# Halves of a tile side by side in one run of columns, and the sum of the own tokens' squares on VectorE

## The chip, the cores and the metric

The program runs on the 8 cores of one Trainium2 chip. The time of a run is the device time of its slowest core in microseconds (us). The kernel before took 303.94 us in the median of 3 runs (303.7 to 305.37).

## The reference, cut to what matters

One trunk layer on a prompt of 2048 tokens and on 8 sequences of 4 new tokens. Everything begins with an RMS normalisation and one input projection, whose columns feed a latent attention, a pooling branch, a convolution branch and gates:

```python
h = rms_norm(x, p['norm_pre'])          # x * rsqrt(mean(x*x) + EPS) * gain
z = h @ p['w_in']
c_q, c_kv, k_r, u_pool, u_conv, gate = jnp.split(z, SPLIT_AT, axis=-1)
```

Every core needs the latents `c_kv` and rotary keys `k_r` (160 columns of `w_in`) of all 2048 prompt tokens and of its own 4 new ones. The other columns it needs for its own 256 prompt tokens, 128 tokens ahead of them (the halo) and the 4 new ones: 388 tokens, held with the channels on the partitions, as `xo` in 8 blocks of 128 channels. Both parts need the sum of the squares of each token. The root is applied after the products.

## The kernel before, in words

float32 precision is reached with float32r products: each operand is split into a rounded part ("hi") and the rest ("lo"), and three of the four products are added.

Stage 1 walks over 17 places, place 0 for the 4 new tokens and places 1 to 16 for the 16 tiles of 128 prompt tokens. A tile comes in as 8 blocks (`kc`) of 128 channels by 128 tokens. For a tile:
- SP loads it (L241). ACT writes its hi part into `xT` (`tile_hi`, L464), VectorE its lo part (`tile_lo`, L559). `xT` holds two tiles. Each tile has a plane of 8 x 128 columns for hi, followed by one for lo.
- TensorE (`tile`) makes three matmuls for each of the 8 blocks: L387 (lo times the hi weights, 160 columns; L391 for block 0), L388 (hi times hi and lo, 256 columns, the token-by-token products whose diagonal holds the sums of squares) and L389 (hi times both halves of the weights, 320 columns).
- VectorE picks the diagonal (`sum_squares`, L570); ACT and VectorE take the latents out of PSUM (L473, L575), ACT squares them (L480).
- Once for four tiles (a quad) follow small steps: the roots and the rotation on POOL (L312, L326 to L330), the latents on VectorE (L583), the keys on ACT (`three_keys`, L505), stores on SP (L258 to L266), and TensorE turns the latents (L434) and then the keys (L438), which ACT and VectorE copy out (L490, L492, L590, L593).

The own tokens are worked in between, one block of 128 channels for a step. ACT writes the hi part (L511, from step 6), VectorE the lo part one step later (L613), ACT squares the block in place one step after that (L516, from step 8). POOL adds block 1 to 7 into block 0 (`own_squares`, L337), at steps 9 to 15, counting `xo_sum`. In steps 15 and 16 ACT and VectorE also split two slabs of weights (L540, L617); this counts `wq_lo`. A slab is 128 columns of the big weight, 512 KB.

The order on each engine is written out by hand in the list `steps`. SP goes through the same list. At step 16 it issues `load_query_weights`: it waits until `xo_sum` is 7, since the loads (L255: 1024, 256 and 130 KB) go where the squares lay. Behind it stand the stores of a quad, and then the loads of slabs 4 and 5 (L244, waiting for `wq_lo` 1 and 2). After tile 16 TensorE sums over the partitions (L403), makes the two query products (48 matmuls, L663), turns quad 3 (L434, L438), makes the pooling product (24 x 324 columns), turns quad 4, and makes the first convolution product (24 x 388 columns). ACT splits slabs 2, 3 and 4 (L656) before it takes tile 16's latents out and before the keys of quads 3 and 4; VectorE has the same order (L651). Then stage 1 ends with all engines meeting, and the next stage begins with L877.

Of the kernel before, what the change touches and what calls it, by code (L numbers as in the profile page):

```python
# [19 lines left out]
F32R = mybir.dt.float32r  # L20
BF16 = mybir.dt.bfloat16
I32 = mybir.dt.int32
ACT = mybir.ActivationFunctionType
# [52 lines left out]
def f32(ap):  # L76
    return ap.bitcast(F32)
# [39 lines left out]
def stage1(nc, a, k):  # L117

    ctx = ExitStack()
    with ctx:  # L120
        def sb(name, shape, dt=F32):
            return ctx.enter_context(nc.sbuf_tensor(name, shape, dt))
# [7 lines left out]
        xr = k["tile_place"]  # L130

        own_pair, junk_x = sb("own_pair", [P, 2, P]), sb("junk_x", [P, 2, P], BF16)
        xT = sb("xT", [P, 2, 2, KC, P], F32R)
        wkv = sb("wkv", [P, KC, 2, KV_COLS], F32R)
        wkv_raw = ring[:, :, :, :].rearrange("p s k n -> p (s k n)")[:, 0:KC * KV_COLS].rearrange("p (k n) -> p k n", k=KC)
        junk = sb("junk", [P, KV_RANK], BF16)
# [67 lines left out]
        def z_of(p, part):  # L204

            return Z[p % 4][0:rows_of(p), part * KV_COLS:(part + 1) * KV_COLS]
# [27 lines left out]
        with nc.Block() as block:  # L234
# [69 lines left out]
            @block.gpsimd  # L304
            def _(pool):
                for t, v in ((k["half"][:, :], -0.5), (ones[:, :], 1.0), (k["avg"][:, :], 1.0 / CONV_W),
                             (k["aT"][:, :, STRIPS, :], 0.0), (k["uT"][:, :, STRIPS, :], 0.0)):
                    pool.memset(t, v).then_inc(s["prep"], 1)
                pool.wait_ge(s["prep"], 5)

                def power(dst, src, done):
                    pool.tensor_tensor(dst, src, k["half"][0:src.shape[0], :].broadcast_to(list(src.shape)), ALU.pow).then_inc(done, 1)  # L312

                def rope(q):
                    n, rows = len(places_of(q)), rows_of(places_of(q)[0])
                    pool.wait_ge(s["z"], upto(q))
                    if q == 0:
                        pool.wait_ge(s["consts"], 32)
                    else:

                        pool.wait_ge(s["kr3"], q)
                    x1, x2 = (zt[0:rows, q % 2, 0:n, KV_RANK + o:KV_RANK + o + HALF] for o in (0, HALF))
                    t0 = tile_of(places_of(q)[0])
                    cos, sin = (cst[0:rows, t0:t0 + n, o:o + HALF] for o in (0, HALF))
                    for j, (x, t) in enumerate(((x1, cos), (x2, sin), (x1, sin), (x2, cos))):
                        pool.tensor_tensor(rope4[0:rows, j, 0:n, :], x, t, ALU.mult).then_inc(s["rope"], 1)  # L326
                    pool.wait_ge(s["rope"], 4 * q + 4)
                    r = [rope4[0:rows, j, 0:n, :] for j in range(4)]
                    pool.tensor_tensor(kr[0:rows, 0:n, 0:HALF], r[0], r[1], ALU.subtract)
                    pool.tensor_tensor(kr[0:rows, 0:n, HALF:ROPE], r[2], r[3], ALU.add).then_inc(s["kr"], 1)  # L330

                def own_squares(kc):

                    pool.wait_ge(s["xo_sq"], kc + 1)
                    if kc > 1:
                        pool.wait_ge(s["xo_sum"], kc - 1)
                    pool.tensor_tensor(xo[:, 0, :], xo[:, 0, :], xo[:, kc, :], ALU.add).then_inc(s["xo_sum"], 1)  # L337

                pool.wait_ge(s["idt"], 16)
                for m in range(2):  # L340
                    pool.tensor_scalar(own_pair[:, m, :], ident[:, :], (m + 1) / D_MODEL, None, ALU.mult).then_inc(s["own_pair"], 1)
                for step, n in steps:
                    if step == "X":
                        if XO_AT + 3 <= n < XO_AT + KC + 2:
                            own_squares(n - XO_AT - 2)
                    elif step == "OWN":
                        pool.wait_ge(s["mean_x"], 1)
                        power(k["root_x"][:, :], k["mean_x"][:, :], k["rx_done"])
                    elif step == "E2":

                        p = places_of(n)
                        c, rows = slice(p[0], p[-1] + 1), rows_of(p[0])
                        pool.wait_ge(s["sk"], n + 1)
                        power(rk[0:rows, c], ssk[0:rows, c], s["rk"])
                        power(rx[0:rows, c], ssx[0:rows, c], s["rk"])
                        rope(n)
                pool.wait_ge(s["x_lo"], PLACES)
                pool.wait_ge(s["idx"], 1)
                gather(pool, a, k, 0, 1)

            @block.tensor
            def _(pe):
                def keep_clock(count):

                    for _ in range(count):
                        pe.matmul(L[:, 0:P], k["avg"][:, :], k["avg"][:, :], start=True, stop=True)

                def tile(p):
                    rows = rows_of(p)
                    if p == 0:  # L370
                        pe.wait_ge(s["prep"], 5)
                        keep_clock(WARM_START)
                    if p >= 2:

                        pe.wait_ge(s["sumsq"], p - 1)
                    if p >= 4:

                        pe.wait_ge(s["z"], p - 3)
                    both = Z[p % 4][0:rows, 0:2 * KV_COLS]

                    pairs = R[p % 2][0:rows, 0:2 * P].rearrange("p (i n) -> p i n", i=2)[:, :, 0:rows]
                    pe.wait_ge(s["x_lo"], p + 1)
                    for kc in range(KC):
                        if p == 0:
                            pe.wait_ge(s["wkv_lo"], kc + 1)
                        if kc:
                            pe.matmul(z_of(p, 0), xT[:, p % 2, 1, kc, 0:rows], wkv[:, kc, 0, :], start=False, stop=False)  # L387
                        pe.matmul(pairs, xT[:, p % 2, 0, kc, 0:rows], xT[:, p % 2, :, kc, 0:rows], start=(kc == 0), stop=(kc == KC - 1))  # L388
                        last = pe.matmul(both, xT[:, p % 2, 0, kc, 0:rows], wkv[:, kc, :, :].rearrange("p i n -> p (i n)"), start=(kc == 0), stop=(kc == KC - 1))  # L389
                        if kc == 0:  # L390
                            pe.matmul(z_of(p, 0), xT[:, p % 2, 1, kc, 0:rows], wkv[:, kc, 0, :], start=False, stop=False)  # L391
                        if p == 0:
                            keep_clock(1)
                    last.then_inc(s["kv_done"], 1)
                    if p == 0:
                        keep_clock(WARM_TILE)
# [57 lines left out]
            def _(act):  # L454
# [4 lines left out]
                def tile_hi(p):  # L459
                    rows = rows_of(p)  # L460
                    act.wait_ge(x_ld[place_of(p)], 16 * landings(p))
                    if p >= 2:
                        act.wait_ge(s["kv_done"], p - 1)
                    act.activation(xT[:, p % 2, 0, :, 0:rows], xr_of(p), ACT.Copy).then_inc(s["x_hi"], 1)  # L464

                def copy_z(p):
                    q = quad_of(p)
# [87 lines left out]
            def _(dve):  # L555
                def tile_lo(p):
                    rows = rows_of(p)
                    dve.wait_ge(s["x_hi"], p + 1)
                    dve.tensor_tensor(xT[:, p % 2, 1, :, 0:rows], xr_of(p), f32(xT[:, p % 2, 0, :, 0:rows]), ALU.subtract).then_inc(s["x_lo"], 1)  # L559

                def sum_squares(p):
                    rows = rows_of(p)
                    if p == 0:
                        dve.wait_ge(s["own_pair"], 2)
                    else:

                        dve.wait_ge(s["sumsq"], p)
                    dve.wait_ge(s["kv_done"], p + 1)
                    src, pick, out = (v[:, :, 0:rows] for v in (R[p % 2][0:rows, 0:2 * P].rearrange("p (i n) -> p i n", i=2), own_pair[0:rows, :, :], junk_x[0:rows, :, :]))
                    dve.scalar_tensor_tensor(out, src, 1.0, pick, ALU.mult, ALU.mult, accum_out=ssx[0:rows, p:p + 1]).then_inc(s["sumsq"], 1)  # L570

                def add_z(p):
                    q = quad_of(p)
# [28 lines left out]
                for step, n in steps:  # L602
                    if step == "X":
# [6 lines left out]
                        if XO_AT < n <= XO_AT + KC:  # L610
                            kc = n - XO_AT - 1
                            dve.wait_ge(s["xo_hi"], kc + 1)
                            dve.scalar_tensor_tensor(xo2[:, 1, kc, :], xo[:, kc, :], cols_of(cols, "g_pre")[:, kc:kc + 1], f32(xo2[:, 0, kc, :]), ALU.mult, ALU.subtract).then_inc(s["xo_lo"], 1)  # L613
                        if n >= WQ_AT:
                            b = n - WQ_AT
                            dve.wait_ge(s["wq_hi"], b + 1)
                            dve.tensor_tensor(wq[:, b, 1, :, :], ring[:, b, :, :], f32(wq[:, b, 0, :, :]), ALU.subtract).then_inc(s["wq_lo"], 1)  # L617
# [1245 lines left out]
```

## Time and profile before

| | value |
|---|---|
| median of 3 runs | 303.94 us |
| time of the profiled execution | 302.94 us |
| its span on core 6, the slowest | 301.4 us |
| spans of cores 0, 2, 4, 6 | 300.8, 301.1, 299.6, 301.4 us |
| spans of cores 1, 3, 5, 7 | 294.7, 296.4, 295.0, 294.7 us |
| TensorE busy / weight loads busy | 274.4 us (91%) / 242.8 us (81%) |
| VectorE / ACT / POOL busy | 197.3 us (65%) / 143.5 us (48%) / 63.5 us (21%) |

The span runs from the first to the last instruction of one core. Busy time of TensorE is not time at its peak: matmuls overlap and their ends are modelled, so the distance from one start to the next says more than a duration. The even cores are 5 to 7 us longer than the odd ones, and the slowest core sets the time. Stage 1 fills the first 93 us.

### The profile page before, as it was taken

The numbers are of one execution on the slowest core, as the hardware profiler recorded it, in microseconds if no ns is written. First come the engines' busy times: TensorE is split into PE (matmuls) and PEld (weight loads), VectorE is DVE, ScalarE is ACT, GpSimd is POOL, SyncE is SP. The second block draws the span as 40 slices with busy tenths as digits, with TensorE's granted clock in tenths as the row PEclk, the third lists the DMA queues.
The fourth block names the chain that finished last, engine by engine and source line by source line (L and its number), as shares of the span: only waits on it lengthen the run. The fifth ranks groups of instructions, "written<-read, shape, count | busy, mean of one in ns | idle before, by whom it ended". The sixth has DMA issues, their size and how long they took to land. (4 is left out here: it accounts for less than half of the span.)

```text
span 301.4 us, 6061 instructions; the slowest of 8 cores (294.7 to 301.4 us)
## 1 busy us (share of the span) xinstructions
PE 274.4 (91%) x1820; PEld 242.8 (81%) x1826; DVE 197.3 (65%) x428; ACT 143.5 (48%) x325; POOL 63.5 (21%) x92
## 2 busy tenths in 40 slices
PE   7799989899879999998999999999999999889970
PEld 7699989799768998887986777687777888679960
DVE  1355789998523777946667579799898723366515
ACT  3426786874524353464617543553444542463310
POOL 1014085838342600000008400000000001001223
PEclk9799999999979999999999999999999999999995
DMA  5978868709134960465424000000000000083004
GB/s 142 299 253 247 234 202 235 231 25 344 52 86 120 310 218 2 102 166 133 151 52 138 1 2 1 0 2 0 3 0 1 2 0 0 3 301 121 0 2 142
DMA packets 21583, 32.59 MB, mean 108 GB/s; under 512 B 9452, under 2 KB 14704, under 8 KB 21424
## 3 DMA queue, kind: packets, MB, share of 16 engines
q1 hardware_dynamic: 20384, 30.43, 33.4%
q0 software_dynamic: 448, 1.31, 1.7%
q10 hardware_dynamic: 720, 0.46, 0.5%
q8 instruction: 16, 0.26, 0.4%
q14 instruction: 15, 0.12, 0.1%
HBM read 28.94 MB, written 2.47 MB: 104 GB/s over the span
## 5 line engine op out<-in xcount | busy, mean ns | idle before, releaser
L663 PE MATMUL ps<-xo,ws 128*128 128x260 f32 (+2 forms) x336 | 51.9, 312 | 0.2 <-DVE ws L651 0.2
L663 PEld LDWEIGHTS ps<-xo,ws 128*128 128x128 f32 x336 | 48.9, 193 | 1.2 <-issue 1.1
L388 PE MATMUL ps<-xT 128*128 128x256 f32 (+1 forms) x136 | 42.4, 313 | 3.0 <-DVE xT L559 3.0
L1322 PE MATMUL ps<-probT,lat 128*128 128x256 f32 x160 | 41.2, 383 | 1.6 <-DVE probT L1437 1.1
L389 PE MATMUL ps<-wkv,xT 128*128 128x320 f32 (+1 forms) x136 | 42.2, 312 | 0.0
L1322 PEld LDWEIGHTS ps<-probT,lat 128*128 128x128 f32 x160 | 27.8, 190 | 6.4 <-issue 3.9
L387 PE MATMUL ps<-wkv,xT 128*128 128x160 f32 (+1 forms) x119 | 29.7, 249 | 2.0 <-DVE wkv L601 2.0
L683 DVE TENSOR_REDUCE mx<-ps 128x1 f32<-128x512 f32 x40 | 26.9, 687 | 6.7 <-PE ps L675 4.3
L710 DVE SCALAR_TENSOR_TENSOR y<-aT,cols,y 128x320 f32<-128x320 f32 x60 | 29.7, 543 | 0.0
L388 PEld LDWEIGHTS ps<-xT 128*128 128x128 f32 (+1 forms) x136 | 24.9, 183 | 4.2 <-issue 3.8
L651 DVE TENSOR_TENSOR ws<-ring,ws 128x1024 fp32r<-128x1024 f32 x14 | 17.3, 1240 | 16.0 <-ACT ws L656 15.7
L1385 ACT ACTIVATE probT<-ps 128x512 f32<-128x512 f32 x20 | 12.0, 598 | 31.8 <-PE ps L1310 31.8
L697 ACT ACTIVATE prob<-ps,nm 128x512 f32<-128x512 f32 x38 | 25.6, 690 | 2.6 <-DVE nm L692 2.6
L389 PEld LDWEIGHTS ps<-wkv,xT 128*128 128x128 f32 (+1 forms) x136 | 25.3, 186 | 0.0
L1589 PEld LDWEIGHTS ps<-mixed,out_w 128*128 128x128 f32 x192 | 23.1, 188 | 0.4 <-issue 0.4
L387 PEld LDWEIGHTS ps<-wkv,xT 128*128 128x128 f32 (+1 forms) x119 | 21.8, 183 | 2.1 <-issue 2.1
L1589 PE MATMUL ps<-mixed,out_w 128*128 128x260 f32 x192 | 23.4, 283 | 0.0
L1310 PE MATMUL ps<-ident,prob 128*128 128x128 f32 x160 | 22.8, 273 | 0.2
L1310 PEld LDWEIGHTS ps<-ident,prob 128*128 128x128 f32 x160 | 19.3, 141 | 3.7 <-issue 1.0
L1437 DVE COPY probT<-ps 128x512 f32<-128x512 f32 x20 | 13.8, 689 | 11.5 <-PE ps L1310 11.0
L672 PE MATMUL ps<-latT,qa 128*128 128x512 f32 x40 | 17.8, 444 | 1.1 <-ACT own_place L697 0.7
L656 ACT ACTIVATE ws<-ring 128x1024 fp32r<-128x1024 f32 x14 | 14.5, 1047 | 8.8 <-DMA ring<-in_slabs 5.6
(222 smaller groups left out, 498.5 us busy)
## 6 DMA issues: line engine op xcount, KB each, us to landing
ring<-in_slabs SPq DMA_DIRECT2D x24, 512.0 KB, 4.7
tile_place<-in_xT SPq DMA_DIRECT2D x12, 512.0 KB, 5.6
ring<-in_xT SPq DMA_DIRECT2D x4, 512.0 KB, 7.8
own_place<-in_xo SPq DMA_DIRECT2D x4, 388.0 KB, 5.8
xres<-in_xo SPq DMA_DIRECT2D x1, 1040.0 KB, 5.8
out_ckv_p<-lat SPq DMA_DIRECT2D x4, 256.0 KB
own_place<-in_w_uq SPq DMA_DIRECT2D x1, 1024.0 KB, 7.0
qst<-qr SPq DMA_DIRECT2D x24, 32.0 KB, 2.6
```

Source lines behind the costliest of these rows:

```text
L387: pe.matmul(z_of(p, 0), xT[:, p % 2, 1, kc, 0:rows], wkv[:, kc, 0, :], start=False, stop=False)
L388: pe.matmul(pairs, xT[:, p % 2, 0, kc, 0:rows], xT[:, p % 2, :, kc, 0:rows], start=(kc == 0), stop=(kc == KC - 1))
L389: last = pe.matmul(both, xT[:, p % 2, 0, kc, 0:rows], wkv[:, kc, :, :].rearrange("p i n -> p (i n)"), start=(kc == 0), stop=(kc == KC - 1))
L651: eng.tensor_tensor(ws[place][:, 1, :, :], raw, f32(ws[place][:, 0, :, :]), ALU.subtract).then_inc(s["slab_lo"], 1)
L663: last = pe.matmul(out, w[:, pw, kc, :], x(px, kc), start=(kc == 0 and m == 0), stop=(kc == KC - 1 and m == 2))
L672: pe.matmul(bank[:, :], q_hi, k["latT"][:, 0, keys], start=True, stop=False)
L683: dve.reduce_max(dst, src, AXX).then_inc(k["mx_done"], 1)
L697: act.activation(dst, bank[:, :], ACT.Exp, bias=k["nm"][:, n, 1:2], accum_out=k["dsum"][:, n, j:j + 1]).then_inc(k["exp"], 1)
L710: dve.scalar_tensor_tensor(y[:, c, :, :], src, tap, y[:, c, :, :], ALU.mult, ALU.add).then_inc(k["conv"], 1)
L1310: last = pe.transpose(TB[fill_no[x] % 2][:, at:at + P], prob[:, (2 * i + e) % 4, kt * P:(kt + 1) * P], ident[:, :])
L1322: last = pe.matmul(OB[:, 0:2 * P], lat[:, kt, :], probT[:, fill_no[x] % 4, at:at + 2 * P], start=(kt == 0), stop=(kt == top))
L1589: last = pe.matmul(OB[m % 2][:, 0:NO], ws[m % SPLITS][:, pw, kc, :], mixed2[:, px, kc, :], start=(q == 0 and t == 0), stop=(q == KC - 1 an ...
```

## The change: what it does

`xT` is laid out as block by half instead of half by block: within a tile the 128 hi columns of a block are followed by its 128 lo columns. The 256 columns that L388 streams become one run instead of two runs 1024 columns apart, and its output is written as one run too. ACT and VectorE write their halves as 8 runs of 128 columns instead of one of 1024. Place 0 keeps its form. All instructions, their sizes and their number stay.

`own_squares` moves from POOL to VectorE. It stands behind the lo part of an own block, and one step later: at steps 10 to 16 instead of 9 to 15, and ahead of the slab split of its step.

```diff
-        xT = sb("xT", [P, 2, 2, KC, P], F32R)
+        xT = sb("xT", [P, 2, KC, 2, P], F32R)
...
                 for step, n in steps:
-                    if step == "X":
-                        if XO_AT + 3 <= n < XO_AT + KC + 2:
-                            own_squares(n - XO_AT - 2)
-                    elif step == "OWN":
+                    if step == "OWN":
...
+                def halves(p, kc):
+
+                    return xT[:, p % 2, kc, :, :].rearrange("p i n -> p (i n)") if p else xT[:, 0, kc, :, 0:DEC]
...
-                    pairs = R[p % 2][0:rows, 0:2 * P].rearrange("p (i n) -> p i n", i=2)[:, :, 0:rows]
+                    pairs = R[p % 2][0:rows, 0:2 * P] if p else R[0][0:DEC, 0:2 * P].rearrange("p (i n) -> p i n", i=2)[:, :, 0:DEC]
...
-                        pe.matmul(pairs, xT[:, p % 2, 0, kc, 0:rows], xT[:, p % 2, :, kc, 0:rows], start=(kc == 0), stop=(kc == KC - 1))
+                        pe.matmul(pairs, xT[:, p % 2, kc, 0, 0:rows], halves(p, kc), start=(kc == 0), stop=(kc == KC - 1))
...
-                    act.activation(xT[:, p % 2, 0, :, 0:rows], xr_of(p), ACT.Copy).then_inc(s["x_hi"], 1)
+                    act.activation(xT[:, p % 2, :, 0, 0:rows], xr_of(p), ACT.Copy).then_inc(s["x_hi"], 1)
...
+                def own_squares(kc):
+
+                    dve.wait_ge(s["xo_sq"], kc + 1)
+                    if kc > 1:
+                        dve.wait_ge(s["xo_sum"], kc - 1)
+                    dve.tensor_tensor(xo[:, 0, :], xo[:, 0, :], xo[:, kc, :], ALU.add).then_inc(s["xo_sum"], 1)
...
+                        if XO_AT + 4 <= n < XO_AT + KC + 3:
+                            own_squares(n - XO_AT - 3)
                         if n >= WQ_AT:
```

## Rows read from the trace of the kernel before

**Rows 1.** The timeline of TensorE on core 6 (start, us, line, operation), 71 to 94 us.
```profile
71.52 6.00 PE L663 MATMUL ps<-xo,qa 128*128 128x260 f32 x48
...
79.30 0.61 PE L438 MATMUL ps<-ident,kr 128*96 128x128 f32 x4 [1.34 <-ACT kr L505]
...
86.15 0.61 PE L438 MATMUL ps<-ident,kr 128*96 128x128 f32 x4 [1.99 <-ACT kr L505]
86.52 6.06 PE L663 MATMUL ps<-xo,ws 128*128 128x388 f32 x24
```

**Rows 2.** The timeline of ACT on core 6, 70 to 86 us.
```profile
76.56 1.06 ACT L656 ACTIVATE ws<-ring 128x1024 fp32r<-128x1024 f32 x1 [5.59 <-DMA ring<-in_slabs]
...
78.00 1.16 ACT L505 ACTIVATE kr<-kr,y 128x96 f32<-128x96 f32 x4
...
84.83 1.17 ACT L505 ACTIVATE kr<-kr,y 128x96 f32<-128x96 f32 x4 [3.79 <-POOL kr L330]
```

**Rows 3.** The timeline of SP's queue on core 6, 60 to 70 us.
```profile
64.36 0.35 SPq L255 DMA_DIRECT2D own_place<-in_w_uq  x1
...
68.12 1.92 SPq L244 DMA_DIRECT2D ring<-in_slabs  x2
```

**Rows 4.** The timeline of POOL on core 6: the first and last of five rows.
```profile
43.20 2.98 POOL L337 TENSOR_TENSOR own_place<-own_place 128x388 f32<-128x388 f32 x2
...
62.53 1.76 POOL L337 TENSOR_TENSOR own_place<-own_place 128x388 f32<-128x388 f32 x1 [1.25 <-ACT own_place L516]
```

**Rows 5.** Engines by stretch on core 6: busy us, granted clock, DMA share, GB/s.
```profile
43.00:58.00 15.00, 13.31 (x106) 12.90 (x105) 14.93 (x29) 12.25 (x33) 10.52 (x13) 1.00 0.81 239
```

**Rows 6.** Matmuls and weight loads (PEld) on core 6, from the start to the end of tile 15.
```profile
63.66 0.28 PE L388 MATMUL ps<-xT 128*128 128x256 f32 x1
...
63.78 0.31 PE L389 MATMUL ps<-wkv,xT 128*128 128x320 f32 x1
...
64.00 0.27 PE L387 MATMUL ps<-wkv,xT 128*128 128x160 f32 x1
64.03 0.19 PEld L388 LDWEIGHTS ps<-xT 128*128 128x128 f32 x1
64.11 0.32 PE L388 MATMUL ps<-xT 128*128 128x256 f32 x1
64.14 0.19 PEld L389 LDWEIGHTS ps<-wkv,xT 128*128 128x128 f32 x1
64.26 0.31 PE L389 MATMUL ps<-wkv,xT 128*128 128x320 f32 x1
...
66.52 0.31 PE L389 MATMUL ps<-wkv,xT 128*128 128x320 f32 x1
```

**Rows 7.** Groups by line and shape, 90 to 200 us: ACT, several runs and one run.
```profile
L968 ACT ACTIVATE qa<-ps 128x256 fp32r<-128x256 f32 x8 | 2.9, 409 | 0.0
...
L964 ACT ACTIVATE qr<-qr 128x256 fp32r<-128x256 f32 x2 | 0.8, 417 | 5.2 <-DVE qr L1040 5.2
```

**Rows 8.** The timeline of VectorE on core 6, 43 to 66 us.
```profile
43.32 1.98 DVE L559 TENSOR_TENSOR xT<-tile_place,xT 128x1024 fp32r<-128x1024 f32 x1
...
47.10 1.21 DVE L559 TENSOR_TENSOR xT<-tile_place,xT 128x1024 fp32r<-128x1024 f32 x1
48.24 1.38 DVE L613 SCALAR_TENSOR_TENSOR xo<-own_place,cols,xo 128x388 fp32r<-128x388 f32 x1
...
55.94 0.68 DVE L613 SCALAR_TENSOR_TENSOR xo<-own_place,cols,xo 128x388 fp32r<-128x388 f32 x1
...
65.94 1.21 DVE L559 TENSOR_TENSOR xT<-tile_place,xT 128x1024 fp32r<-128x1024 f32 x1
```

**Rows 9.** One line's instructions on core 6: durations in ns, minimum, median, maximum.
```profile
L1058 DVE TENSOR_TENSOR sgr<-sg,rb x2: 552/554/556, 102.8 to 109.9; 128x388 f32<-128x388 f32 x2
```

**Rows 10.** The timeline of TensorE on core 2.
```profile
87.26 4.50 PE L663 MATMUL ps<-xo,ws 128*128 128x388 f32 x24
```

**Rows 11.** TensorE by stretch on core 6: busy us, granted clock.
```profile
88.00:90.00 2.00, 2.00 (x8) 0.50 0.95 262
```

More of the change, by code:

```diff
@@ L330, in rope @@
                     pool.tensor_tensor(kr[0:rows, 0:n, HALF:ROPE], r[2], r[3], ALU.add).then_inc(s["kr"], 1)
[L332 to L337, printed above, removed]
                 pool.wait_ge(s["idt"], 16)
@@ L386, in tile @@
                         if kc:
-                            pe.matmul(z_of(p, 0), xT[:, p % 2, 1, kc, 0:rows], wkv[:, kc, 0, :], start=False, stop=False)
-                        pe.matmul(pairs, xT[:, p % 2, 0, kc, 0:rows], xT[:, p % 2, :, kc, 0:rows], start=(kc == 0), stop=(kc == KC - 1))
-                        last = pe.matmul(both, xT[:, p % 2, 0, kc, 0:rows], wkv[:, kc, :, :].rearrange("p i n -> p (i n)"), start=(kc == 0), stop=(kc == KC - 1))
+                            pe.matmul(z_of(p, 0), xT[:, p % 2, kc, 1, 0:rows], wkv[:, kc, 0, :], start=False, stop=False)
+                        pe.matmul(pairs, xT[:, p % 2, kc, 0, 0:rows], halves(p, kc), start=(kc == 0), stop=(kc == KC - 1))
+                        last = pe.matmul(both, xT[:, p % 2, kc, 0, 0:rows], wkv[:, kc, :, :].rearrange("p i n -> p (i n)"), start=(kc == 0), stop=(kc == KC - 1))
                         if kc == 0:
-                            pe.matmul(z_of(p, 0), xT[:, p % 2, 1, kc, 0:rows], wkv[:, kc, 0, :], start=False, stop=False)
+                            pe.matmul(z_of(p, 0), xT[:, p % 2, kc, 1, 0:rows], wkv[:, kc, 0, :], start=False, stop=False)
                         if p == 0:
@@ L558, in tile_lo @@
                     dve.wait_ge(s["x_hi"], p + 1)
-                    dve.tensor_tensor(xT[:, p % 2, 1, :, 0:rows], xr_of(p), f32(xT[:, p % 2, 0, :, 0:rows]), ALU.subtract).then_inc(s["x_lo"], 1)
+                    dve.tensor_tensor(xT[:, p % 2, :, 1, 0:rows], xr_of(p), f32(xT[:, p % 2, :, 0, 0:rows]), ALU.subtract).then_inc(s["x_lo"], 1)
                 def sum_squares(p):
```

## The prediction

> **What bounds the kernel now.** I read the spans of the cores first: the even ones are the long ones, so I follow core 6, the slowest. The timeline of TensorE comes next. The reader is to see there that up to tile 16 it runs with few gaps, and that between tile 16 and the meeting at 93 us it stands still twice for the same reason, the keys that ACT makes: 1.34 us ahead of 79.30 and 1.99 us ahead of 86.15 [rows 1]. Then I follow that wait backwards through ACT. It stood idle for 5.59 us until a slab landed at 76.56, and from there it goes on without a break: split of slab 4, what tile 16 left, keys of quad 3 at 78.00; the second keys wait for POOL at 84.83, and POOL in its turn for sums that ACT and VectorE could only make after the same split [rows 2]. So the convolution product starts at 86.52, 10.0 us behind the landing of slab 4, whatever TensorE does before. The landing is bound by SP: query weights issued at 64.36, slabs behind them at 68.12 and landing 8.4 us later [rows 2, 3]. And SP's issue at 64.36 is released by the last own sum on POOL, which ends at 62.53 + 1.76 = 64.29 [rows 4]. This is the chain to watch: **last own sum, query weights, slab 4, keys, convolution product**. Last I read the stretch from 43 to 58 us: VectorE is busy 14.93 of 15.00 us, so there it and not TensorE paces the tiles [rows 5].
>
> **Part 1, the layout.** What a shorter pair matmul could give: in a block L388 starts 0.11 us behind L387, and L389 0.15 behind L388 (64.00, 64.11, 64.26) [rows 6]. A one-run product of 260 columns takes 6.00 / 48 = 0.125 us [rows 1], so the 0.15 looks like a price for two runs. But at the start of a tile, where L388 follows a 320-column matmul, the same two-run form goes to L389 in 63.78 - 63.66 = 0.12 us [rows 6], what 0.125 makes for 256 columns. So two runs cost nothing there. What is slow is the place behind L387: its 160 columns are shorter than the loading of the next weights. Loads of L388 and L389 start 0.11 us apart, and the matmul L389 starts 0.12 us behind its own load (64.14 to 64.26) [rows 6]. The new layout leaves the loads alone. I take 0 for this part. The other end is 0.15 - 0.12 = 0.03 us, or 0.035 with the unrounded pitch, for 7 blocks of 16 tiles: 112 x 0.035 = 3.9 us. The 0.12 row is the same instruction with the same operands, so it is the nearest, and it says 0.
>
> The Trainium skill, "TensorE: Matmul & The Clock Gate", section "LDWEIGHTS", says that a weight load costs its columns divided by 1.2 in ns, 107 ns for 128 columns. By that rule the load of L389 is as long as a clean stream of 256 columns and the edit returns 0; by reading the pitch as a price for the two runs it would return 3.9 us. The rows' 0.11 us from load to load agrees with the rule.
>
> The writes: ACT and VectorE now write 8 runs. On ACT, 256 columns in several runs took 409 ns and in one run 417 ns [rows 7]. I take 0; at most 0.05 us an instruction, 0.1 us on each tile's way.
>
> **Part 2, the sums leave POOL.** Seven VectorE instructions are stretched while an L337 runs: two L559 (1.98 against 1.21 us), four L613 (1.38 against 0.68) and one L617 (as L559, with as many elements); one of either kind and its unstretched like stand in [rows 8]. That is 3 x 0.77 + 4 x 0.70 = 5.1 us of waiting that VectorE loses. On POOL nothing is gained: behind its sums stand the roots and rotations, and the one that the end waits for comes after 80 us.
>
> The Trainium skill, "SBUF — State Buffer", section "SBUF: two separate sides", says that the port pair shared by VectorE and GpSimd is held exclusively for a whole instruction. If all seven POOL sums of some 1.1 us blocked in full, 7.7 us would be freed and the last own sum would be limited by TensorE's pace alone, at the lower end below; the rows show 5.1, and the sum goes by them.
>
> **Part 3, the sums arrive on VectorE.** The nearest instruction, an addition-like TENSOR_TENSOR of 128x388 in SBUF, takes 554 ns [rows 9]. Starts in a busy queue are 0.07 to 0.08 us closer than durations (L559: 1.21 us, next start after 1.14 [rows 8]), so one costs 0.48 us, seven 3.4 us. No new wait opens: the squares that it needs were made a step before.
>
> Where is VectorE at tile 16? From 43.32 to 65.94 are 22.62 us for six tiles [rows 8]. Without 5.1 and with six sums (2.9) it is 20.4, 3.40 us a tile, so L559 of tile 16 would start at 63.7. TensorE needs 66.52 + 0.15 - 63.66 = 3.0 us a tile [rows 6] and twice some 0.8 us for the turning (my estimate for two overlapping groups like the 0.61 of [rows 1]): 3.3 on average. The two paces are so close, and the heavy steps so unevenly spread, that each will wait for the other a few times. I take 64.2 (1.7 us earlier than before), with 63.7 and 64.7 as ends. Behind it come L559 (1.14) and the seventh own sum (0.55): it ends at 65.9. Before, the sum ended at 64.29. **The release of the query weights comes 1.6 us later, although VectorE is 1.7 us ahead**, because it now stands in step 16, behind a tile, and not in step 15 on an engine of its own. I take 1.5, ends 1.1 and 2.1.
>
> **The sum.** SP's queue behind the wait (three loads, two stores, slabs 4 and 5) is as long as before; `wq_lo` comes at about 67.0 and holds nothing. So slab 4 lands at about 78.1 and the convolution product starts at 88.0. TensorE reaches the keys of quad 3 some 1.3 us sooner and stands 1.34 + 1.3 + 1.5 = 4.1 us there. The rest of the kernel starts from the meeting and is moved as a whole. 302.94 of the profiled execution + 1.5 = 304.4; the median of the runs shown is 1.0 above that execution, so **305.4 us**, with 304.6 and 306.2 for the ends of the delay, the writes' 0.1 us inside them.
>
> The clock is a term of its own. On core 6 the convolution product took 6.06 us for 24 matmuls [rows 1], on core 2 4.50 for the same [rows 10]; from 88 to 90 us core 6 was granted 0.50, the 1.2 GHz level [rows 11], after TensorE had stood for 1.99 us. So such a stretch costs 1.5 us. It can come again (nothing changes), come to core 2 or twice (up to +1.5), or fall under the pooling product, which has 2 us of cover (down to -1.5).
>
> **The rivals.**
> - *The two runs do cost.* One mechanism, in L388 behind L387, 0.035 us each. For: 0.15 us against 0.125. Against: the 0.12 us at the start of a tile. Tiles 1 to 9 would bring tile 10 forward by up to 63 x 0.035 = 2.2 us, all of it early enough to move the own sums; the chain then comes 0.7 us sooner, 303.2. If TensorE keeps all 3.9 us to tile 16, 303.94 + 1.5 - 3.9 = 301.5, faster. It decides from 0.014 us a matmul on, where 112 of them make up for the 1.5.
> - *The transfer does not follow its issue.* If slab 4 lands when the memory lets it (the odd cores read at the same time), the delay is hidden and TensorE's 1.3 to 1.7 us count: 302.3. For: the landing takes 8.4 us for 0.5 MB. Against: the query weights, 1.4 MB, and the stores stand ahead of the slabs in the same queue, so the backlog begins with the issue.
> - *The clock stretch moves under cover.* The 4.1 us of standing now lies ahead of the pooling product; if the slow stretch falls there and not in the convolution product, 303.9.
> - *The clock falls once more.* Longer standing, and core 2 is hit as well: 306.9.
>
> **How the numbers follow.** My forecast 0.46; two runs 0.18 (half of it below 302.4); transfer 0.08; stretch under cover 0.14; stretch once more 0.14. A measurement tells about 0.5%, 1.5 us, from no change; that is just the size of the forecast, so its case falls half on either side of 305.46. Faster: 0.09 + 0.08 = 0.17. Slower: 0.23 + 0.14 = 0.37. The rest, 0.46, is within. The range from 302.3 to 307.0 leaves out the fast half of the first rival and the tails of the transfer and of the last; the likeliest case's own is 304.6 to 306.2.
>
> **What would show it.** In the changed trace: L388 to L389 still 0.15 us apart behind L387 and 0.12 at a tile's start (if 0.12 everywhere, part 1 is wrong); no L559, L613 or L617 above 1.3, 0.7, 1.3 us (part 2); seven additions of 0.55 us, the last ending at 65.9 (part 3); L255 at 65.9 on core 6; ACT's L656 released by the slab near 78.1; TensorE standing about 4 us ahead of L438 near 81; the stage's last product from 88.0. Wrong if L255 is issued before 64.4, or if the landing stays at 76.6.

## The result and the profile after

The changed kernel takes 305.04 us in the median of 20 runs (303.34 to 306.25), the kernel before 303.69 us in 20 runs beside it (301.44 to 305.37). The ratio is 1.0045, with a 95% interval from 1.0029 to 1.0062: slower by 1.35 us in the medians, where 1.5 was forecast. The changed kernel was measured a second time, against its own runs of before, and gave 1.0040 (1.0020 to 1.0060). Executions more than 1.5% above the fastest of their kernel, or with one die over 1% longer than the other at a lower granted clock (the longest took 331 us), are left out of all ratios.

The profiled execution of the changed kernel took 305.02 us; its spans are 303.3, 303.4, 300.4, 303.3, 300.4, 298.9, 302.5 and 300.9 us. I read core 6 again. The line numbers have moved: L553 is the lo part (before L559), L571 the own sum (L337), L614 the own lo part (L613), L620 the slab split (L617), L381 to L385 the three matmuls of a block (L387 to L391), L428 and L432 the turning (L434, L438), L499 the keys (L505), L659 and L666 split and slab product (L656, L663).

TensorE behind tile 16 (start, us, line, operation), the answer to [rows 1]:

```profile
69.57 5.99 PE L666 MATMUL ps<-xo,qa 128*128 128x260 f32 x48
75.40 0.60 PE L428 MATMUL ps<-ident,lat 128*128 128x128 f32 x4
79.54 1.06 PE L432 MATMUL ps<-ident,kr 128*96 128x128 f32 x4 [3.54 <-ACT kr L499]
80.25 5.94 PE L666 MATMUL ps<-xo,ws 128*128 128x324 f32 x24
...
86.82 4.53 PE L666 MATMUL ps<-xo,ws 128*128 128x388 f32 x24
```

TensorE reached the query products sooner, 69.57 instead of 71.52 us by the clock of the core (0.6 us sooner if one counts from tile 10, as below), and stands 3.54 us ahead of quad 3's keys instead of 1.34. The second stop, 1.99 us before, is gone, because the pooling product between the two has become 5.94 us long: the slow clock fell there. The windows of the same core show it, with a granted clock of 0.50, the 1.2 GHz level, from 82 to 84 us (busy us of TensorE and of its weight loads, VectorE, ACT, POOL, then granted clock, DMA share, GB/s):

```profile
43.00:58.00 15.00, 13.43 (x104) 13.02 (x104) 14.28 (x34) 11.26 (x30) 5.46 (x8) 1.00 0.80 230
...
82.00:84.00 2.00, 2.00 (x9) 2.00 (x9) 1.58 (x5) 0.00 (x0) 2.00 (x5) 0.50 0.04 5
```

In the first of them VectorE has 14.28 us of work against 14.93 in [rows 5], with five more instructions. SP's queue and ACT, the answers to [rows 3] and [rows 2]:

```profile
65.24 0.35 SPq L255 DMA_DIRECT2D own_place<-in_w_uq  x1
...
68.78 1.59 SPq L244 DMA_DIRECT2D ring<-in_slabs  x2
```

```profile
76.80 1.06 ACT L659 ACTIVATE ws<-ring 128x1024 fp32r<-128x1024 f32 x1 [7.81 <-DMA ring<-in_slabs]
78.23 1.16 ACT L499 ACTIVATE kr<-kr,y 128x96 f32<-128x96 f32 x4
...
85.07 1.17 ACT L499 ACTIVATE kr<-kr,y 128x96 f32<-128x96 f32 x4 [3.78 <-POOL kr L330]
```

And VectorE, the answer to [rows 8] and, with the own sums now here, to [rows 4]:

```profile
41.95 1.21 DVE L553 TENSOR_TENSOR xT<-tile_place,xT 128x1024 fp32r<-128x1024 f32 x1
43.09 0.61 DVE L614 SCALAR_TENSOR_TENSOR xo<-own_place,cols,xo 128x388 fp32r<-128x388 f32 x1
43.63 0.55 DVE L571 TENSOR_TENSOR own_place<-own_place 128x388 f32<-128x388 f32 x1
...
60.08 1.23 DVE L553 TENSOR_TENSOR xT<-tile_place,xT 128x1024 fp32r<-128x1024 f32 x1 [0.46 <-ACT xT L458]
...
63.47 1.22 DVE L553 TENSOR_TENSOR xT<-tile_place,xT 128x1024 fp32r<-128x1024 f32 x1
64.61 0.56 DVE L571 TENSOR_TENSOR own_place<-own_place 128x388 f32<-128x388 f32 x1
```

L553 of tile 10 took 1.98 us before and takes 1.21 now, the own lo part behind it 0.61 instead of 1.38, and the own sum 0.55. The last own sum ends at 65.17, and the query weights leave at 65.24.

These clock times mislead if they are compared straight. The first tiles arrive at other times in each execution and on each core: tile 10's lo part began at 40.8 to 44.4 us in the profile before and at 41.4 to 43.8 in this one. So from here on I count from the start of tile 10's lo part on the same core ("T10"). The table has the means of the eight cores of one profiled execution each, worked out from the same four rows of every core:

| us behind T10, mean of 8 cores | tile 16's lo part | query weights issued | convolution product starts | next stage starts (L880) |
|---|---|---|---|---|
| before | 22.61 | 21.03 | 41.74 | 47.35 |
| after | 21.33 | 23.10 | 43.59 | 49.11 |
| after, second profile | 21.15 | 22.92 | 43.44 | 48.69 |

VectorE is 1.28 us ahead at tile 16, the query weights leave 2.07 us later, the convolution product starts 1.85 us later, the next stage 1.76 us later. TensorE arrives at quad 3's keys 0.72 us sooner (33.82 instead of 34.54) and stands there for 2.47 us in the mean instead of 0.52. What happens ahead of tile 10 does not show in such distances.

Behind the release the cores part, and the means hide it. Before, all eight issued the query weights 21.02 to 21.04 us behind T10, but ACT began the split of slab 4 at 30.24 us behind T10 on core 1 and at 33.62 on core 0, and the convolution product started between 40.18 and 43.73. SP and ACT of the kernel before on core 0 (T10 at 42.49), then on core 1 (T10 at 41.08):

```profile
63.53 0.35 SPq L255 DMA_DIRECT2D own_place<-in_w_uq  x1
76.11 1.06 ACT L656 ACTIVATE ws<-ring 128x1024 fp32r<-128x1024 f32 x1 [5.97 <-DMA ring<-in_slabs]
```

```profile
62.11 0.35 SPq L255 DMA_DIRECT2D own_place<-in_w_uq  x1
71.32 1.07 ACT L656 ACTIVATE ws<-ring 128x1024 fp32r<-128x1024 f32 x1 [2.60 <-DMA ring<-in_slabs]
```

In each pair of neighbouring cores (0 and 1, 2 and 3, and so on) the one whose tile 10 starts later by its own clock also splits slab 4 later behind T10, by 1.1 to 3.4 us. Before, these were the even cores, the long ones. Over the nine profiles with the old order of SP, those of the experiments included, it holds for 31 of 36 pairs, and in four of the other five the two are less than 0.25 us apart at tile 10. That neighbours share something on the way of the slab is an inference; no run moved one core alone. The spread also says how far such a mean can be trusted: the layout alone (below) has the release of before and differs from it by 0.44 us at the convolution product and 0.67 at the next stage.

### The profile page after: what moved, and what is told of

Its sections match the earlier page's. It is cut to its first block and busy times, and to the rows that moved or that the text cites. A ratio compares the mean times of both kernels' runs of the same rounds, so it can differ in the third digit from the quotient of the medians.

```text
span 303.4 us, 6067 instructions; the slowest of 8 cores (298.9 to 303.4 us)
## 1 busy us (share of the span) xinstructions
PE 274.5 (90%) x1826; PEld 242.7 (80%) x1826; DVE 195.6 (64%) x435; ACT 143.6 (47%) x325; POOL 53.8 (18%) x85
## 3 DMA queue, kind: packets, MB, share of 16 engines
HBM read 28.94 MB, written 2.47 MB: 104 GB/s over the span
## 5 line engine op out<-in xcount | busy, mean ns | idle before, releaser
L666 PE MATMUL ps<-xo,ws 128*128 128x260 f32 (+2 forms) x336 | 51.9, 312 | 0.2 <-DVE ws L654 0.2
L666 PEld LDWEIGHTS ps<-xo,ws 128*128 128x128 f32 x336 | 48.9, 193 | 1.3 <-issue 1.2
L381 PE MATMUL ps<-wkv,xT 128*128 128x160 f32 (+1 forms) x119 | 29.3, 246 | 0.2 <-DVE wkv L602 0.2
L1313 PE MATMUL ps<-ident,prob 128*128 128x128 f32 x160 | 22.8, 273 | 0.0
L381 PEld LDWEIGHTS ps<-wkv,xT 128*128 128x128 f32 (+1 forms) x119 | 21.7, 182 | 0.4 <-issue 0.4
L659 ACT ACTIVATE ws<-ring 128x1024 fp32r<-128x1024 f32 x14 | 14.6, 1048 | 11.3 <-DMA ring<-in_slabs 8.0
```

Of the source, the lines that this page charges most:

```text
L381: pe.matmul(z_of(p, 0), xT[:, p % 2, kc, 1, 0:rows], wkv[:, kc, 0, :], start=False, stop=False)
L666: last = pe.matmul(out, w[:, pw, kc, :], x(px, kc), start=(kc == 0 and m == 0), stop=(kc == KC - 1 and m == 2))
L1313: last = pe.transpose(TB[fill_no[x] % 2][:, at:at + P], prob[:, (2 * i + e) % 4, kt * P:(kt + 1) * P], ident[:, :])
```

## The experiments

Theory A was the chain of the prediction: last own sum, query weights, slab 4, keys, convolution product. The rivals are named in the expectations. The ratio is always to the kernel before on the same chip. The table of means goes on:

| us behind T10, mean of 8 cores | tile 16 | query weights | convolution product | next stage | ratio (95%) |
|---|---|---|---|---|---|
| layout only | 22.62 | 21.04 | 42.18 | 48.02 | 0.9996 (0.9957 to 1.0034) |
| own sums only | 21.24 | 23.00 | 43.81 | 49.17 | 1.0058 (1.0025 to 1.0091) |
| before, late release | 22.62 | 23.91 | 44.59 | 50.27 | 1.0079 (1.0048 to 1.0110) |
| last own sum in step 15 | 21.69, 21.53 | 21.20, 21.03 | 42.09, 41.62 | 48.02, 47.69 | 1.0026 (0.9994 to 1.0058), 0.9999 (0.9973 to 1.0025) |
| one column on POOL | 20.60 | 18.70 | 39.60 | 45.07 | 0.9901 (0.9867 to 0.9935) |
| before, slabs first | 22.82 | 25.73 | 40.46 | 45.80 | 0.9929 (0.9894 to 0.9963) |
| after, slabs first | 21.17, 21.91, 21.29 | 24.55, 25.30, 24.68 | 39.27, 40.04, 39.42 | 44.40, 45.48, 44.59 | 0.9886, 0.9893, 0.9890 (the last: 0.9855 to 0.9924) |
| the same, two places for keys | 21.05 | 24.44 | 39.18 | 44.42 | 0.9884 (0.9829 to 0.9939) |

### The layout alone

```diff
-        xT = sb("xT", [P, 2, 2, KC, P], F32R)
+        xT = sb("xT", [P, 2, KC, 2, P], F32R)
...
-                        pe.matmul(pairs, xT[:, p % 2, 0, kc, 0:rows], xT[:, p % 2, :, kc, 0:rows], start=(kc == 0), stop=(kc == KC - 1))
+                        pe.matmul(pairs, xT[:, p % 2, kc, 0, 0:rows], halves(p, kc), start=(kc == 0), stop=(kc == KC - 1))
```

> Only the layout of xT changes; the own sums stay on POOL. Theory A (the query weights are released later, and slab 4 behind them): nothing of the loss is left, 1.000 of before within 0.3%; L388 to L389 stay 0.15 us apart behind L387; seven VectorE instructions are stretched by 0.7 us again. Rival B (writing and reading the new layout costs or gives something by itself): a ratio of at least 1.003 or at most 0.997.

Measured: 0.9996 (0.9957 to 1.0034). Seven VectorE instructions are stretched again, to 1.98 to 2.00 and 1.38 us. TensorE on core 6, around the start of a tile, in the new layout (L391 to L395 are the block's matmuls here):

```profile
63.00 0.28 PE L392 MATMUL ps<-xT 128*128 128x256 f32 x1
63.12 0.31 PE L393 MATMUL ps<-wkv,xT 128*128 128x320 f32 x1
...
63.33 0.28 PE L391 MATMUL ps<-wkv,xT 128*128 128x160 f32 x1
63.45 0.32 PE L392 MATMUL ps<-xT 128*128 128x256 f32 x1
63.60 0.31 PE L393 MATMUL ps<-wkv,xT 128*128 128x320 f32 x1
```

One run of 256 columns goes on to the next matmul in 0.12 us at a tile's start and in 0.15 us behind the 160-column one, as two runs did in [rows 6]. So the layout neither gives nor costs anything that shows, for TensorE or for the writes: ACT's hi part takes 1051 ns in the mean (1053 before), VectorE's unstretched lo part 1.21 to 1.23 us as before. That the wait behind L387 is for the next weights was read from [rows 6] and fits; no run varied the loads themselves.

### The own sums alone

```diff
-                    pool.tensor_tensor(xo[:, 0, :], xo[:, 0, :], xo[:, kc, :], ALU.add).then_inc(s["xo_sum"], 1)
+                    dve.tensor_tensor(xo[:, 0, :], xo[:, 0, :], xo[:, kc, :], ALU.add).then_inc(s["xo_sum"], 1)
...
+                        if XO_AT + 4 <= n < XO_AT + KC + 3:
+                            own_squares(n - XO_AT - 3)
```

> The old layout with the own sums on VectorE. Theory A: the whole loss, ratio 1.0045 (1.003 to 1.006); the query weights are issued 1.8 us later, counted from the start of tile 10's lo part, than before; TensorE stands 3 to 4 us ahead of quad 3's keys on most cores. Rival B (layout): no more than 1.001.

Measured: 1.0058 (1.0025 to 1.0091), the whole loss, with the release at 22.8 to 23.5 us behind T10 on every core. The stop ahead of quad 3's keys was 1.6 to 4.9 us; only three cores lie within the 3 to 4 that I had written.

### Nothing but a later release

```diff
                     sp.wait_ge(s["xo_sum"], KC - 1)
+                    sp.wait_ge(s["x_lo"], PLACES)
```

> The kernel before, whose query weights also wait until VectorE has split tile 16 (L559 of step 16 ended at 67.15 us, where the last own sum ended at 64.29). Nothing else changes. Theory A: the release comes 2.8 us later and so does all that follows, ratio 1.007 (1.004 to 1.010). Rival C (the release is hidden): 1.000.

Measured: 1.0079. All engines do what they did before; only SP waits, 2.88 us longer, and the convolution product starts 2.85 us later. This takes the chain by itself: in the mean of the cores, about a microsecond at the release is a microsecond at the product. That the two agree to 0.03 us is chance; against the layout alone, whose release is that of before, the product is 2.41 us later. On core 6:

```profile
66.38 0.35 SPq L256 DMA_DIRECT2D own_place<-in_w_uq  x1
...
70.72 1.46 SPq L244 DMA_DIRECT2D ring<-in_slabs  x2
```

```profile
77.23 1.06 ACT L657 ACTIVATE ws<-ring 128x1024 fp32r<-128x1024 f32 x1 [7.11 <-DMA ring<-in_slabs]
```

T10 is 42.48 there, so the weights left 23.90 us behind it; in the profile before, T10 was 43.32 and they left at 64.36, 21.04 behind [rows 3].

### The last own sum one step sooner, still on VectorE

```diff
-                        if XO_AT + 4 <= n < XO_AT + KC + 3:
+                        if XO_AT + 4 <= n < XO_AT + KC + 2:
                             own_squares(n - XO_AT - 3)
...
+                        if n == XO_AT + KC + 1:
+                            own_squares(KC - 1)
```

> The changed kernel, but the last own sum stands in step 15, behind that step's slab split, instead of in step 16. SP's order is the old one. Theory A: the query weights are issued 21.0 to 21.3 us behind the start of tile 10's lo part (22.8 in the changed kernel, 21.0 before), and the loss is gone: ratio 0.999 (0.996 to 1.002). Rival E (any own sum on VectorE costs, wherever it stands): 1.003 or more.

Measured: 1.0026 (0.9994 to 1.0058), with the release at 21.2 us; this left both theories standing, so I ran it again beside the changed kernel.

> The last own sum in step 15 once more, since its first ratio, 1.0026 with 0.9994 to 1.0058, leaves both theories standing. Theory A: below the changed kernel by 0.003 to 0.005, ratio 0.998 to 1.002. Rival E (any own sum on VectorE costs): like the changed kernel within 0.001.

> The changed kernel itself once more, on one chip with the next one. Theory A: ratio 1.0045 (1.002 to 1.007); from the start of tile 10's lo part to the issue of the query weights 22.8 to 23.4 us, to the convolution product's start 43.6 us in the mean of the cores. It also asks what the stores at the end cost: where the two cores of a pair make their last addition within 1 us of each other, 6 to 7 us lie between it and the span's end; where they are 3 us or more apart, 3 to 4.5 us.

Measured: 0.9999 (0.9973 to 1.0025) against 1.0040 (1.0020 to 1.0060) for the changed kernel on the same chip. The intervals still overlap, by 0.0005, and the order is that of theory A. VectorE on core 6 in steps 15 and 16 of the second of these runs (T10 at 46.78), and SP:

```profile
65.51 0.55 DVE L571 TENSOR_TENSOR own_place<-own_place 128x388 f32<-128x388 f32 x1
...
67.12 0.55 DVE L571 TENSOR_TENSOR own_place<-own_place 128x388 f32<-128x388 f32 x1
...
68.24 1.21 DVE L553 TENSOR_TENSOR xT<-tile_place,xT 128x1024 fp32r<-128x1024 f32 x1
```

```profile
67.74 0.35 SPq L255 DMA_DIRECT2D own_place<-in_w_uq  x1
```

With the last of the seven sums ahead of tile 16's lo part, the release is back at 21.20 and 21.03 us and the convolution product at 42.09 and 41.62, and no loss can be told from the noise. So the loss lay in the place of one 0.55 us instruction. It also shows that being 0.9 and 1.1 us ahead at tile 16 brought nothing here, since the release was where it had been before.

### What the sums on POOL cost VectorE

```diff
-                    pool.tensor_tensor(xo[:, 0, :], xo[:, 0, :], xo[:, kc, :], ALU.add).then_inc(s["xo_sum"], 1)
+                    pool.tensor_tensor(xo[:, 0, 0:1], xo[:, 0, 0:1], xo[:, kc, 0:1], ALU.add).then_inc(s["xo_sum"], 1)
```

> The kernel before, whose own sums on POOL add only 1 column of the 388; the other 387 are left out. It prices what the sums on POOL cost VectorE. Theory A: no VectorE instruction is stretched by 0.7 us any more; from tile 10's to tile 16's lo part 20.1 us (19.8 to 20.6) instead of 22.6, since TensorE's pace of 3.3 us a tile then binds and not all of the 5.1 us comes back; the query weights go out 2.5 us sooner and the ratio is 0.992. Rival (the stretching has another cause than the shared reads with POOL): 22.6 and 1.000.

Measured: 0.9901 (0.9867 to 0.9935). VectorE's groups on core 6, 43 to 71 us (busy, mean ns of one, idle time before them and its releaser), first in the kernel before, then in this one:

```profile
L559 DVE TENSOR_TENSOR xT<-tile_place,xT 128x1024 fp32r<-128x1024 f32 x7 | 10.0, 1435 | 0.0
L613 DVE SCALAR_TENSOR_TENSOR xo<-own_place,cols,xo 128x388 fp32r<-128x388 f32 x5 | 6.2, 1240 | 0.0
```

```profile
L559 DVE TENSOR_TENSOR xT<-tile_place,xT 128x1024 fp32r<-128x1024 f32 x7 | 8.7, 1243 | 2.2 <-ACT xT L464 2.2
L613 DVE SCALAR_TENSOR_TENSOR xo<-own_place,cols,xo 128x388 fp32r<-128x388 f32 x5 | 3.1, 626 | 0.0
```

The means fell from 1435 and 1240 to 1243 and 626 ns, and VectorE now waits 2.2 us for ACT. So the stretching was the work of POOL's additions over 388 columns; whether by their reads or their writes, this run does not part. Tile 16's lo part came 20.6 us behind T10 instead of 22.61, 0.5 later than the 20.1 that I had written: of 5.1 us that VectorE was freed of, 2.0 came back. Most of the rest went into VectorE's waits for ACT, and ACT in its turn waited for TensorE and, for 1.3 us on core 6, for the store of the keys. The release came 2.33 us sooner; that it is more than 2.0 fits POOL's last addition, which takes 0.76 us on core 6 instead of 1.76.

### Slabs 4 and 5 ahead of the query weights

```diff
-                        if n == PLACES - 1:
-                            load_query_weights()
...
                             sp.wait_ge(s["wq_lo"], m + 1)
                             load_slab(m + SLOTS)
+                        load_query_weights()
```

> The changed kernel, but SP issues slabs 4 and 5 ahead of the query weights, which go behind them in step OWN, some 3 us later than now; they are needed only near 108 us. Theory A: slab 4 then lands 3 to 5 us behind its own issue and no longer depends on the last own sum; both stops of TensorE ahead of the keys shrink or go; the convolution product starts 4 to 6 us sooner than in the changed kernel, and the ratio to before is 0.985 (0.975 to 0.992). Rival C (the landing is set by what the memory gives, or the loss lies in the stores at the end): the ratio stays above 0.997.

> The kernel before with only SP's order changed: slabs 4 and 5 ahead of the query weights. Theory A: the chain through the last own sum is cut here too, so most of the gain is here: ratio 0.992 (0.987 to 0.997). It stays behind the changed kernel with the same order by the 1.6 us that VectorE is ahead at tile 16 there: 0.005 between the two. Rival D (leaving POOL never helped VectorE anything that counts): the two are alike within 0.001.

> The changed kernel with slabs 4 and 5 first once more, beside the kernel before with that order on the same chip. Theory A: ratio 0.987, and the convolution product starts 39.2 us behind the start of tile 10's lo part on every core. Rival D: as e5.

> The changed kernel with slabs 4 and 5 first, beside the kernel with two places for the keys on the same chip: ratio 0.989 (0.985 to 0.993), from tile 10's to tile 16's lo part 21.0 to 22.6 us by core, where ACT's wait for the store of the keys is the longer the later the core is.

Measured: 0.9886 (0.9826 to 0.9947), 0.9893 (0.9848 to 0.9938) and 0.9890 for the changed kernel with this order, 0.9929 for the kernel before with it. TensorE, SP and ACT of the first, on core 6, where T10 is 46.55:

```profile
79.89 0.60 PE L431 MATMUL ps<-ident,kr 128*96 128x128 f32 x4
80.25 3.80 PE L665 MATMUL ps<-xo,ws 128*128 128x324 f32 x24
...
85.33 0.61 PE L431 MATMUL ps<-ident,kr 128*96 128x128 f32 x4 [0.84 <-ACT kr L498]
85.70 4.52 PE L665 MATMUL ps<-xo,ws 128*128 128x388 f32 x24
```

```profile
67.02 3.84 SPq L244 DMA_DIRECT2D ring<-in_slabs  x2
70.97 0.37 SPq L255 DMA_DIRECT2D own_place<-in_w_uq  x1
```

```profile
71.11 2.94 ACT L658 ACTIVATE ws<-ring 128x1024 fp32r<-128x1024 f32 x3
```

ACT's splits of slabs 2, 3 and 4 (the last fence) now follow each other without a wait, the first stop is gone on all eight cores, the second is 0.65 to 0.84 us, and neither product is slow. The query weights leave 24.6 us behind T10, later than in any kernel with the old order; on core 6 the first product that reads them starts at 106.1 us, and TensorE waits for nothing there. This decides against rival C: the ratio is 1.1% below the kernel before, and so some 1.5% below the changed kernel. Two things go at once here, the wait for the last own sum and the 1.4 MB ahead of the slabs; no run parts them. The spread of the cores behind the release goes with them: the product starts 14.7 to 14.8 us behind the query weights' issue on every core.

It also bears on what moving the sums is worth once the chain is cut: the convolution product 40.46 us behind T10 with the sums on POOL, 39.27 to 40.04 with them on VectorE. On one chip it was 40.46 against 40.04 and 0.9929 against 0.9893, where I had expected 1.6 us and 0.005. The intervals overlap, so as a time this is likely and not shown. Part of the lead is lost behind tile 16: from its lo part to the product are 17.64 us with the sums on POOL and 18.10 to 18.13 with them on VectorE, where the last own sum (0.48 us) stands ahead of the slab split that releases the load.

### Two places for the keys

In the second of these profiles the convolution product was expected 39.2 us behind T10 on every core. It was there on cores 4 and 5 only, and up to 40.68 on the others: tile 16's lo part came between 21.06 and 22.57 us behind T10. ACT stood ahead of quad 2's keys until the store of quad 1's keys had landed, on core 0 of the third profile:

```profile
58.93 1.17 ACT L498 ACTIVATE kr<-kr,y 128x96 f32<-128x96 f32 x4 [2.10 <-DMA out_krope_p<-kr]
```

That this wait is the longer the later the core is, as I had written for the third profile, did not hold: core 5 (T10 at 43.71) did not wait for the store, and core 3 (T10 at 41.41) did.

```diff
-                    if q:
+                    if q >= 2:
 
-                        act.wait_ge(s["lt_done"], 2 * q)
-                        act.wait_ge(s["outs"], 32 * q)
+                        act.wait_ge(s["lt_done"], 2 * (q - 1))
+                        act.wait_ge(s[f"outs{q % 2}"], 32 * (q // 2))
...
-                        out, src = kr3[0:rows, j, :].rearrange("p (i n) -> p i n", i=3), kr[0:rows, j, :].unsqueeze(1).broadcast_to([rows, 3, ROPE])
+                        out, src = kr3[0:rows, q % 2, j, :].rearrange("p (i n) -> p i n", i=3), kr[0:rows, j, :].unsqueeze(1).broadcast_to([rows, 3, ROPE])
```

> The changed kernel with slabs 4 and 5 first, and with two places for the keys (kr3) in turn, so that the keys of quad 2 no longer wait until the store of quad 1's keys has landed (ACT stood up to 2.9 us there). If that wait is what held VectorE at tile 15 on some cores: from tile 10's to tile 16's lo part 20.4 to 21.1 us on every core instead of 21.0 to 22.6, the convolution product 39.0 us behind tile 10's lo part on every core, and a ratio 0.001 to 0.004 below the next kernel's. Rival: something else spreads the cores, and they are spread from 21.0 to 22.6 again.

Measured: from T10 to tile 16's lo part 21.03 to 21.10 us and to the convolution product 39.15 to 39.22 on all eight cores, where the kernel beside it had 21.05 to 21.79 and 39.16 to 39.90. ACT no longer waits for the store ahead of quad 2's keys on any core, but 0.85 to 0.87 us for POOL. So that wait was the cause of the spread, as far as one profile of each shows. In time it could not be told apart, 0.9884 against 0.9890, where I had expected 0.001 to 0.004.

## Why the prediction came out as it did

**What bounds the kernel.** The chain from the last own sum to the convolution product was read rightly: held back alone, the release moved the product by 2.4 to 2.9 us for 2.88. What the prediction did not see is how far the landing of slab 4 differs from core to core at one and the same release, by 3.4 us in the kernel before. It took the even cores as the long ones and did not ask why.

**Part 1.** The layout was priced at 0. It measured 0.9996, and the pitch of 0.15 us stayed, which decides more than the time, whose interval leaves room for 1 us either way. The row that decided was the one where the same instruction follows a longer matmul. The Trainium skill's price of a weight load, 107 ns ("TensorE: Matmul & The Clock Gate", "LDWEIGHTS"), is on the side of the result and agrees with the 0.11 us from load to load in [rows 6].

**Part 2.** The stretched instructions are gone, as said. The Trainium skill's exclusive port pair ("SBUF — State Buffer", "SBUF: two separate sides") has the right engines: with one column on POOL the stretching was gone. But VectorE lost 0.7 to 0.77 us per POOL instruction here and not the whole 1.1, so going by the rows was right.

**Part 3.** The own sum was put at 0.55 us and takes 0.55 to 0.56 in six of seven cases on core 6 and 0.68 in one. The step that was mis-sized is the pace to tile 16: I took 1.7 us of lead, and it is 1.0 to 1.6, 1.28 in the mean of the cores. What I left out is the wait of ACT for the store of the keys, which before was mostly covered by a late VectorE and now holds tile 15 on five cores (0.46 us on core 6); on cores 1, 2 and 5, which it does not hold, the lead is 1.6. Therefore the release came 1.8 to 2.4 us later, 2.07 in the mean, where I had 1.5 with ends of 1.1 and 2.1. Of these 0.57 us, 0.42 are the lead and 0.1 is the 1.6 of my own sum, which I had rounded down to 1.5. TensorE's lead at the keys, put at 1.3 us, was 0.72.

**The sum.** 1.76 us later at the start of the next stage and 1.95 at the last addition (1.34 and 1.40 in the second profile), 1.35 in the medians. That the total came nearer to 1.5 than its main term did is luck: the term was 0.57 us too small. The interval of the ratio, 0.9 to 1.9 us, does not exclude that the whole of it arrived, and the maximum over eight cores whose starts differ by 3 us, and the clock, can hide some; no run parts these. The ends of the forecast's own case, 304.6 and 306.2, do not follow from their terms either: a delay of 1.1 us gives 305.0 and not 304.6, one of 2.1 gives 306.0. The times that I gave for single events (release at 65.9, landing at 78.1, product from 88.0) missed by 0.7 to 1.3 us on core 6, because I took for granted that tile 10 would start at 43.32 again; it started at 41.95. They should have been given as distances.

**The clock.** Before, the slow stretch fell into the convolution product on cores 0, 4 and 6 (5.94 to 6.06 us). After, it fell there on cores 0, 2 and 7, and into the pooling product on cores 1, 3, 4 and 6 (4.85 to 6.05 us), where the stop that follows shrank by about as much. These four had stood 2.86 to 4.20 us ahead of quad 3's keys, the other four 1.15 to 2.00. With the own sums alone the pooling product was slow behind stops of 3.42, 3.42 and 4.90 us and not behind one of 3.29, so a longer stop makes it likelier and not certain. So the rival "the stretch moves under cover" happened on half the cores beside the forecast, and "once more" in so far as seven cores have it instead of three.

**The rivals.** "The two runs do cost" fell with the layout alone. "The transfer does not follow its issue" fell, for the mean of the cores, with the late release and with slabs first; on the single core, the 3.4 us between landings at one release are of its kind.

## What to carry to other kernels

Before work is moved from one engine to another, ask who waits for its last piece and where in the new engine's order that piece stands: here seven sums went to an engine that was 1.3 us ahead with them, and the last stood 1.8 to 2.4 us later. A load that is needed 40 us later should not stand in the queue ahead of one that is needed now; putting the slabs first was worth 0.7% in the kernel before and some 1.5% in the changed kernel (from 1.0045 to 0.989), more than the 0.45% that the move cost. And give event times as distances from an event on the same core.

## What was not expected of the hardware

The stores at the end. In the kernel before the last addition and the end of the span were 2.7 to 3.4 us apart on all cores; in the changed kernel 3.7 to 6.9. SP's wait for them on cores 0 before and 1 after:

```profile
SPq L1569 <- DMA out_yT<-oT: 2.2, 1, 2.2
```

```profile
SPq L1572 <- DMA out_yT<-oT: 6.0, 1, 6.0
```

The long ones go with two neighbouring cores that finish together, each by its own clock. On cores 0 and 1 after, the last additions end 0.1 us apart, and 6.7 and 6.9 us follow; in the run with one column on POOL cores 2 and 3 are 0.04 apart with 7.2 and 7.1; in before with slabs first cores 2 and 3 are 0.4 apart with 6.1 and 6.4. Before, the pairs were 4.1 to 6.5 us apart. The bytes are the same. In the second profile of the changed kernel the pairs were 2.4 to 4.9 us apart, with 2.6 to 4.2 us, so it is no mark of the change; no run set the distance on purpose, so that the two share something is an inference. In the two profiled executions it outweighs the change, though: the slowest core after (core 1) entered the next stage at 91.10 us, sooner than the 93.05 of the slowest before (core 6), and still ended 2.0 us later, having lost 3.6 us more between its last addition and its end.
